# An order of steps found by trying each ready kind of work some way ahead, and the eighth gate load into the buffers of the normalised rows

### What does this kernel compute?

```python
proj = h @ w_in                       # h = rms_norm(x); q, k, v of both branches, gates ga, gb
y_a = differential_attention(...)     # 4 heads, two softmaxes each, ALiBi over all 4112 keys
y_b = windowed_gqa(...)               # 8 heads, 2 kv heads, window of 128 on both sides, sinks
merged = sigmoid(ga) * (y_a @ w_ba) + sigmoid(gb) * (y_b @ w_bb)
h = x + merged @ w_o
h = h + (silu(n @ w_gate) * (n @ w_up)) @ w_down      # n = rms_norm(h), width 2816
return rms_norm(h, norm_final)[:, 16:]
```

### What was edited?

At each turn where more than one kind of work can begin within 0.05 us, each is tried: the builder takes it, goes on by the old rule for 40 us of its assumed time, notes how much of that time TensorE did no useful work (idle time, and a fixed cost with each visit to scores), and goes back. The option with the least loss is taken, the old choice being preferred by a margin of 0.05 us. Gate load 7 gets a buffer of 4 KB a partition, which is that of the two `hsb` tiles, and is issued once the last transpose `tr` of the tile before has read them. In the first tile it is issued with loads 2 to 6.

```diff
+MARGIN, HORIZON = 0.05, 40.0
...
+    hsb_at = (B.off + 63) // 64 * 64
     hsb = [B.alloc("hsb", [128, D], BF16) for _ in range(2)]
+    sg_hsb = nc.alloc_sbuf_tensor_at("sg_hsb", [128, 2, 512], F32, offset=hsb_at)
...
     def gate_slot(T, f):
-        if f in (0, 7):
-            return 0, 2 * T + (1 if f == 0 else 2)
+        if f == 7:
+            return 12, T + 1
+        if f == 0:
+            return 0, T + 1
...
-                for f in range(2, 7):
+                for f in range(2, 8):
                     load_gates(0, f)
...
-            elif k == "Y" and st[2:] == (1, 1):
+            elif k == "tr" and st[2] == 3 and st[1] < 7:
                 T = st[1]
-                sp.wait_ge(p_m, 8 * T + 1)
-                load_gates(T, 7)
+                sp.wait_ge(t_job, ring[st]["j"] + 1)
+                load_gates(T + 1, 7)
...
+            pick = self.first_of(options, late)
+            near = [o for o in options if o[0] <= options[0][0] + 0.05]
+            if len(near) > 1:
+                loss = {}
+                for o in near:
+                    loss[o] = self.ahead(o) + (0.0 if o == pick else MARGIN)
+                pick = min(near, key=lambda o: loss[o])
+            self.take_option(pick)
...
+    def first_of(self, options, late):
+        first = [o for o in options if o[0] <= options[0][0] + 0.05]
+        return min(first, key=lambda o: -1 if late and o[2] == "f" else o[1])
...
+    def ahead(self, option):
+        keep = dict(self.at), list(self.bank), list(self.token), list(self.whole), list(self.later), list(self.exps), list(self.biases), list(self.metas)
+        spot = self.a, self.b, self.f, self.inside, self.useful, len(self.steps), len(self.visits)
...
+        begin, useful = self.at["pe"], self.useful
+        picked = False
+        while self.open() and self.at["pe"] < begin + HORIZON:
...
+                self.take_option(self.first_of(options, late))
+            elif option[0] > self.at["pe"] + 0.05:
+                self.at["pe"] = option[0]
+                self.flush(option[0] + 0.05)
+            else:
+                self.take_option(option)
+                picked = True
+        loss = self.at["pe"] - begin - (self.useful - useful)
```

```diff
-                    if f == 0:
-                        rd["sg", T, 7] = rd["m"] + 8.0
...
             elif k == "tr":
                 rd["mT", st[1]] = self.run("dve", ["job"], 1.13) + 0.34
                 self.give(b, rd["mT", st[1]], ("job", name))
+                if st[2] == 3:
+                    rd["sg", st[1] + 1, 7] = rd["job"] + 6.0
```

More of the change, by code:

```diff
@@ L282, in ring_job, with __init__, __setitem__, back @@
     return None, False, False
+class Undo(dict):
+    def __init__(self, *a):
+        super().__init__(*a)
+        self.log = None
+    def __setitem__(self, key, value):
+        if self.log is not None:
+            self.log.append((key, self.get(key)))
+        super().__setitem__(key, value)
+    def back(self):
+        for key, value in reversed(self.log):
+            if value is None:
+                del self[key]
+            else:
+                super().__setitem__(key, value)
+        self.log = None
 class Order:
@@ L295, in __init__ @@
         self.at = dict(pe=0.0, act=0.0, dve=0.0, pool=0.0)
-        self.ready = {("q", 0, HEADS[0]): 12.0, ("qm", 0): 24.0, ("qb", 0): 40.0}
+        self.ready = Undo({("q", 0, HEADS[0]): 12.0, ("qm", 0): 24.0, ("qb", 0): 40.0})
         self.bank = [2.0, 2.0, 2.0, 2.0, 0.0, 0.0]
@@ L299, in __init__ @@
         self.whole = [False] * 6
-        self.of = {}
-        self.behind = {}
+        self.of = Undo()
+        self.behind = Undo()
         self.later = []
-        self.done = set()
+        self.done = Undo()
         self.exps = []
@@ L306, in __init__ @@
         self.metas = [("mA", 0), ("mB", 0)]
+        self.last_meta = {(x["T"], x["br"]): x["v"] for x in pvs if x["meta"]}
+        self.a = self.b = self.f = 0
+        self.inside = False
+        self.useful = 0.0
         self.pv_of = {x["e"]: x["v"] for x in pvs if not x["meta"]}
@@ L402, in emit @@
         self.steps.append(st)
-        self.done.add((k, st[1]["m"] if k == "s" else st[1]["v"]) if k in "sv" else st)
+        self.done[(k, st[1]["m"] if k == "s" else st[1]["v"]) if k in "sv" else st] = True
         if k == "s":
@@ L652, in metas_used @@
     def metas_used(self, T, br):
-        last = max(x["v"] for x in self.pvs if x["meta"] and x["br"] == br and x["T"] == T)
-        return ("v", last) in self.done
+        return ("v", self.last_meta[T, br]) in self.done
     def when(self, st):
@@ L702, in build @@
         part += [8.0] * (len(fill) - len(part))
[L703 to L721, removed]
+        self.fill, self.share, self.part = fill, share, part
@@ new lines, in build @@
+        while self.open():
+            if self.settle():
+                continue
+            options, late = self.options()
+            if not options:
+                self.at["pe"] += 0.2
+                assert self.at["pe"] < 1e5, "the order does not end"
+                continue
+            pick = self.first_of(options, late)
[6 more added lines that the diff above has]
+            self.take_option(pick)
@@ L722, in build, with open, settle @@
+        return self.steps
+    def open(self):
+        return self.a < len(self.pairs) or self.b < len(self.pvs) or self.f < len(self.fill) or self.later or self.exps
+    def settle(self):
+        now = self.at["pe"]
+        self.flush(now + 0.05)
+        for st in list(self.later):
+            if st[0] in ("yt", "bt") or not self.may(st):
                 if st[0] == "fin":
                     break
-            if taken:
                 continue
[L726 to L731, removed]
-                    continue
@@ L733, in build @@
[L733 to L779, removed]
@@ L780, in build @@
-            self.at["pe"] = now + 0.2
-            assert now < 1e5, "the order does not end"
-        return self.steps
+            on_pool = st[0] == "fin" and st[3] in (1, 3, 4)
+            busy = now if on_pool else self.at["dve"] if st[0] in ("fin", "rs", "fo") else now
+            if self.when(st) <= now and busy <= now + 0.2:
+                self.later.remove(st)
+                self.emit(st)
+                return True
+            if st[0] == "fin":
+                break
+        a, pairs = self.a, self.pairs
@@ new lines, in settle @@
+        if a < len(pairs) and pairs[a]["br"] == "B" and self.may(("s", pairs[a])):
+            group = [u for p in pairs[a:a + 2] for u in p["units"] if p["T"] == pairs[a]["T"] and p["br"] == "B"]
+            unseeded = [u for u in group if ("seed", u["e"]) not in self.ready]
+            held = sum(t > 1e8 for t in self.bank)
+            if unseeded and held < SEED_HELD and any(w and t <= now for w, t in zip(self.whole, self.bank)):
+                self.seed(unseeded[0])
+                return True
@@ new lines, in settle, with options @@
+        return False
+    def options(self):
+        now, pairs, pvs, fill = self.at["pe"], self.pairs, self.pvs, self.fill
+        a, b, f = self.a, self.b, self.f
+        options = []
+        late = a < len(pairs) and f < len(fill) and self.part[f] < self.share[a] - LEADS[pairs[a]["T"]]
+        if a < len(pairs) and self.may(("s", pairs[a])):
+            n, k, begin = self.fitting(max(now, self.when(("s", pairs[a]))), a)
+            if k == n or k >= 2:
+                options.append((begin, 0, "s", k))
+        if b < len(pvs) and self.may(("v", pvs[b])):
+            options.append((max(now, self.when(("v", pvs[b]))), 1, "v", 0))
+        turn = [st for st in self.later if st[0] in ("yt", "bt")]
+        if not self.inside and turn and self.may(turn[0]):
+            options.append((max(now, self.when(turn[0])), 2, "t", turn[0]))
+        if not self.inside and self.metas and self.may(self.metas[0]):
+            options.append((max(now, self.when(self.metas[0])), 2, "m", 0))
+        if f < len(fill) and self.may(fill[f]):
+            options.append((max(now, self.when(fill[f])), 3, "f", 0))
+        options.sort(key=lambda o: o[:3])
+        return options, late
@@ new lines, in first_of, with take_option @@
+    def first_of(self, options, late):
+        first = [o for o in options if o[0] <= options[0][0] + 0.05]
+        return min(first, key=lambda o: -1 if late and o[2] == "f" else o[1])
+    def take_option(self, pick):
+        now, a = self.at["pe"], self.a
+        if pick[0] > now + 0.05:
+            self.at["pe"] = min(pick[0], now + 0.2)
+            return
+        if pick[2] == "s":
+            group = self.pairs[a:a + pick[3]]
+            v = dict(m=len(self.visits), units=[u for p in group for u in p["units"]], pairs=group, T=group[0]["T"], br=group[0]["br"])
+            for mark in ("pass_end", "blocks_end"):
+                if mark in group[-1]:
+                    v[mark] = group[-1][mark]
+            self.visits.append(v)
```

(54 more changed lines are left out.)

### What does the profiler show before the change?

How to read it: one execution, slowest core, us unless ns; L and a number is a source line. 1 busy time by engine, 2 the same in 40 slices (tenths; PEclk the granted TensorE clock), 3 DMA queues, 4 the chain that set the end, 5 groups by cost and what they waited for, 6 DMA issues and landing times.

```text
span 2422.3 us, 55836 instructions; the slowest of 8 cores (2393.9 to 2422.3 us)
## 1 busy us (share of the span) xinstructions
PE 2337.3 (96%) x17044; PEld 1205.9 (50%) x17044; DVE 1092.5 (45%) x2218; ACT 1374.1 (57%) x2421; POOL 500.3 (21%) x710
## 2 busy tenths in 40 slices
PE   6999999999899999999999999999999999999998
PEld 3555444444455455555555555554555555554443
DVE  3434211131444564455445544554555455546542
ACT  2323276755467666767676667665676567665111
POOL 2111011112321321133113301330133012311200
PEclk9999999999999999999999999999999999999999
DMA  9799466677897473346335633573356335635352
GB/s 202 151 195 178 97 207 170 182 180 211 210 195 168 162 248 122 102 159 242 126 107 169 253 102 115 173 246 110 100 176 238 110 120 174 217 111 189 134 194 105
DMA packets 153378, 402.56 MB, mean 166 GB/s; under 512 B 16288, under 2 KB 58528, under 8 KB 151056
## 3 DMA queue, kind: packets, MB, share of 16 engines
q1 hardware_dynamic: 107136, 308.49, 38.5%
q0 software_dynamic: 45968, 90.51, 18.6%
HBM read 362.20 MB, written 88.64 MB: 186 GB/s over the span
## 4 chain that ended last, share of the span: by engine, by line
PE 87%; DMA 7%; ACT 2%; issue 2%; DVE 1%; POOL 0%; SPq 0%; ACTq 0%; DVEq 0%; POOLq 0%
PE psf L1319 26%; PE psf L1216 13%; PE psf L1334 12%; PE psf L1181 7%; PE psf L1270 7%; PE psf L1298 5%; PE psf L1282 3%; DMA sgG<-g_scr 3%; PE psf L1135 2%; DMA g_scr<-gst 2%; PE psf L1132 2%; PE psf L1120 2%; PE psf L1108 2%; DMA Wqb<-w_qb 1%; PE psf L1229 1%
## 5 line engine op out<-in xcount | busy, mean ns | idle before, releaser
L1412 ACT ACTIVATE Pt<-psf,cst 128x512 bf16<-128x512 f32 x1160 | 718.3, 691 | 247.8 <-PE psf L1216 164.7
L1319 PE MATMUL psf<-mT,Wr 128*128 128x512 bf16 x2816 | 657.1, 379 | 5.6 <-DVE hidT L1662 2.4
L1319 PEld LDWEIGHTS psf<-mT,Wr 128*128 128x128 bf16 x2816 | 255.9, 98 | 319.2 <-issue 56.5
L1216 PE MATMUL psf<-kvv,Pt 128*128 128x129 bf16 x5664 | 407.2, 221 | 4.8 <-DVE acc L1576 2.3
L1216 PEld LDWEIGHTS psf<-kvv,Pt 128*128 128x128 bf16 x5664 | 350.8, 98 | 117.1 <-issue 55.9
L1415 ACT ACTIVATE Pt<-psf 128x512 bf16<-128x512 f32 x444 | 248.2, 599 | 151.2 <-PE psf L1216 77.1
L1334 PE MATMUL psf<-Wr,hidT 128*128 128x512 bf16 x1408 | 329.8, 379 | 2.5 <-DVE h L1666 1.1
L1270 PE MATMUL psf<-Zt,Wg 128*128 128x512 bf16 x1024 | 238.2, 384 | 1.6 <-ACT gst L1430 1.2
L1544 DVE SCALAR_TENSOR_TENSOR psf<-wtab,psf 128x512 f32<-128x512 f32 x256 | 163.9, 690 | 160.5 <-PE psf L1181 160.3
L1181 PE MATMUL psf<-qn,kvk 64*128 64x512 bf16 x708 | 217.3, 382 | 12.5 <-ACT gst L1430 7.3
L1181 PE MATMUL psf<-qs,kvk 64*128 64x512 bf16 x708 | 217.3, 382 | 12.4 <-DVE sgG L1632 11.4
(11 more groups left out here) (126 smaller groups left out, 2333.4 us busy)
## 6 DMA issues: line engine op xcount, KB each, us to landing
Wr<-w_scr SPq DMA_DIRECT2D x316, 512.0 KB, 4.7
g_scr<-gst SPq DMA_DIRECT2D x128, 256.0 KB, 4.3
sgG<-g_scr SPq DMA_DIRECT2D x64, 512.0 KB, 10.8
w_scr<-w_units POOLq DMA_DIRECT2D x40, 512.0 KB, 15.4
kvv<-v_scr POOLq DMA_DIRECT2D x16, 1032.0 KB, 7.3
xt<-x SPq DMA_DIRECT2D x32, 512.0 KB, 8.9
kvk<-k_scr POOLq DMA_DIRECT2D x32, 512.0 KB, 6.0
h<-x SPq DMA_DIRECT2D x32, 512.0 KB, 6.8
```

Of the source, the lines that this page charges most:

```text
L1216: ins = pe.matmul(PS3[:, 4 + qb // 2, at:at + 129], lhsT=pt[:, qb * 128:(qb + 1) * 128], rhs=va, start=(x["first"] and qb in (0, 2)), stop ...
L1319: ins = pe.matmul(bank(rbank(name)), lhsT=w[:, c * 256 + f % 2 * 128:c * 256 + (f % 2 + 1) * 128], rhs=mT[:, c, :], start=(c == 0), stop=( ...
L1412: act.activation(out=Pt[u["e"] % NPT][:, :], in_=sbank(u), func=AF.Exp, scale=0.125, bias=cst[:, col:col + 1]).then_inc(a_p, 1)
```

### How long did it take before?

| | before |
|---|---|
| median of 3 runs | 2429.82 us (2425.95 to 2639.67) |
| profiled execution | 2423.82 us, span 2422.3 us |
| cores | 2393.9 to 2422.3 us |
| TensorE busy (page part 1) | 2337.3 us, 96% |
| VectorE, ScalarE, GpSimd busy | 45%, 57%, 21% |
| granted clock, core by core | 0.993 to 0.998 |
| DMA | 402.56 MB, 166 GB/s |

### What was expected?

TensorE was taken as the bound, busy 2337.3 of 2422.3 us. Savings of 3 us (load), 10 (search) and 5 (score pairs) sum to 18, so 2429.8 - 18 = 2412 us, range 2397 to 2427.

### Did it help?

The edit saved 1.2% of the run time.

| | before | after |
|---|---|---|
| median | 2429.3 us | 2398.09 us |
| ratio | | 0.9884 (0.9870 to 0.9899) |
| profiled execution, its span | 2423.82, 2422.3 us | 2400.39, 2398.8 us |
| cores | 2393.9 to 2422.3 us | 2374.6 to 2398.8 us |
| TensorE busy, idle on the slowest core | 2337.3, 85.0 us | 2327.7, 71.1 us |

A forecast was written before the change was run, and what follows sets the result against it.

The forecast's parts named there:

- within 2%: Whole kernel: time within 2% of before, chance 0.96; faster by over 2% 0.03, slower by over 2% 0.01.
- a quarter of 42 us of idle time: TensorE's idle time behind the projections, 57 us less 15 of gate waits: the search saves a quarter, 10 us.
- No order of steps can save more idle time than that: TensorE behind the projections: idle stretches of 14.7, 33.4 and 9.2 us, together 57 us, cap what any order saves.
- Better grouping of score pairs: Score matmul pairs cost 0.307 us against 0.233 in long runs, 52 us overall; better grouping saves a tenth, 5 us.
- The load was put at 3 us, for less traffic: Eighth gate load: leaves DMA's busy stretch, saving 3 us; the 14.7 us gate wait was for the third pair.
- The strongest way to the other side: Gate stretch comes earlier, loads don't; third-pair wait grows 2 to 3 us in seven tiles, about 18: 2432 us. No separate chance.

### Why the prediction landed in its range, and which of its terms were wrong

The forecast was 2412 us (2397 to 2427), 18 us less than before; measured were 2398.1 us and 28 us less. The direction and the "within 2%" held. The figure is 1 us above the lower end of the range, because the terms of the sum were wrong in size, one of them too large and two too small; that it still fell inside is in part luck.

**The main cause of the gain is the order of the steps.** With the load back in its old place and the changed order kept, the kernel is 19.9 us faster than before; with the load moved and the old order kept, 5.6 us. Both together give 28.2. Turned round, to prefer the option with more lost time, the same search made the kernel 13.3 us slower (9.2 to 17.7). So it is the quality of the order, as the builder's account has it (its own sum of assumed times, made before anything runs), and not the reshuffling. With the load moved, four orders ran: the change, the search looking 10 us ahead for 40, the old order, and the greater loss. The account ranks them as the chip does: 26.3 us saved, 11.1, none and 23.5 lost, where 28.2, 20.6, 5.6 and -13.3 were measured.

**The search was put at 10 us, a quarter of 42 us of idle time; it brought 17 to 23** (17.0 us with the load in its old place, 28.2 less 5.6 with the load moved). This is the step that failed most. No row stood behind the quarter. What the search could find was there to be read without a chip: the builder charges 53.6 us of idle time to the order before and 27.3 us to the one after, and the traces of the fastest cores give back 22.3 us of the 23.8 us that the account saves over seven tiles.

**"No order of steps can save more idle time than that" treated 57 us as the ceiling; the visible idle time isn't the whole of what an order loses.** The gain stayed below 57 us, so the ceiling itself was not put to the test, but what it counts was incomplete. In the stretch of the seven tiles on the fastest core, 14.3 us left the idle time, and 8.0 us left the time shown as busy, though the matmuls stayed the same, 17044 in the whole kernel. The granted clock was 1.00 there in both. The ends of matmuls are modelled and overlap the next start: in long runs a matmul is shown 379 ns long and the next begins after 233 (657.1 us over 2816 of them). So the first 0.15 us or so of a wait can count as busy. That this is where the 8.0 us went is a reading that fits and was not tested by itself: the idle pieces that the waits view lists fell from 63 to 33, which by this estimate is 4 to 5 us. The Trainium skill, in "Perfetto Trace Analysis", section "Identifying the Most-Contended Engine", says that the busy share of the matmul row is not a good measure of how close a kernel is to its roofline, as pipelined matmuls look smaller in the trace. This trace agrees that it is not, with those 8.0 us of busy time that a better order saved.

**Better grouping of score pairs was put at 5 us; it gave none.** There are 404 visits to scores in both orders, and a score pair costs 0.307 us before and 0.305 after. The search does charge a fixed cost for each visit, but there was no room in it: of 404 visits, 402 took the full two pairs already.

**The load was put at 3 us, for less traffic; it brought 5.6 us with the old order and about 8 with the new, by another way.** The prediction read the wait of the second tile, saw four multiplications ahead of it, and ruled for all tiles that the third gate pair was waited for, never the eighth. That holds for later tiles, and those waits stayed. In the first tile it was the eighth. Its load was issued at 623.27 us behind five loads of weights, landed 23.1 us later, and held VectorE for 7.49 us and TensorE for 6.84. In the changed kernel it is issued at 619.26 us, ahead of the weights, and lands 13.3 us later. With the load moved and the old order kept, the first tile's median over the cores fell from 238.2 to 232.6 us, which is the whole 5.6. The longest wait (6.8 us) and the longest landing (23.1 us) both stood in the rows that the prediction quoted, and they were this one event. With the changed order and the load in its old place the wait came back, 6.14 us on VectorE. TensorE then lost 5.25 us not to the gate multiplication but to an accumulation queued behind it. In the same page's section "Tensor Engine Instruction (MATMUL, LD_WEIGHTS)" the Trainium skill says that VectorE works strictly first in, first out; the trace agrees: the last values product on TensorE had run by 640.95 us (640.56 + 0.39), but the accumulation starts only at 645.98 us, right behind the held multiplications (644.78 us, 1.28 long).

**The strongest way to the other side was real, and smaller than feared.** The prediction named as its rival that denser packing would meet the third gate pair's loads early and add about 18 us over seven tiles. VectorE's waits for gates behind the first tile did grow on the slowest core, from 12.3 to 19.7 us (17.7 in a second profile of the changed kernel), and TensorE's from 8.5 to 14.0 us (9.4 in the second). That took 1 to 5.5 us of the gain, not all.

**Open:** the search with the load in its old place, in an order of its own, gained 17.0 us (12.6 to 21.3) where its account promised 26.6. Longer gate waits explain 4.5 us of the difference, above all the wait for the eighth load in the first tile, 11.8 us on VectorE; the other 5 us weren't traced. Nor was it settled why the slowest core loses less than the fastest with the greater loss (13.3 against 21.3 us).

### What carries over to other kernels?

Where a builder keeps an account of its order, print its idle time and its per-stage ends before and after a change to the order, and check the old one against a trace: here 23.8 us promised over seven tiles were 22.3 us on the fastest core of the chip. Beside it, count what the account can't see, here waits for loads whose assumed landing is fixed: an order searched 10 us ahead, with a gain of 11 us in the account, ran 20.6 us faster, with the eighth load moved and TensorE's gate waits at 3.0 us for 15.3. Compare the account with the fastest core first, tile by tile. And when one tile's wait is explained, look at the longest wait by itself before the explanation is spread over all tiles.

### What did the runs show of the hardware?

A gate load of 512 KB, 10.8 us in the median, took 23.1 us when it was issued about a microsecond behind five others of its size, and 13.3 us when it was issued just ahead of them; over all tiles, the eight loads in a buffer of their own took 3.3 to 17.0 us (median 6.2). A wait for it on VectorE reaches TensorE by whatever is queued behind it, so the profile may name an accumulation where the cause is a load. And of the time that a better order saved between matmuls, a third (8.0 of 22.3 us) came out of what the profile shows as TensorE's busy time, and not out of its idle time.
